# The output projection of a transformer-like trunk in two token halves, with the routing of a mixture of experts reworked

**Trace summary.** One profiled execution on the slowest core, in us unless ns is written; L12 is line 12 of the kernel. 1 busy time (PEld: TensorE's weight loads), 2 busy tenths in 40 slices (PEclk: granted clock), 3 DMA queues, 4 the chain that ended last, 5 costly groups with the idle time before them and its releaser, 6 DMA issues.

```text
span 2527.6 us, 29002 instructions
## 1 busy us (share of the span) xinstructions
PE 2343.1 (93%) x11128; PEld 1945.5 (77%) x11128; DVE 1618.2 (64%) x1412; ACT 1207.0 (48%) x893; POOL 205.8 (8%) x222
## 2 busy tenths in 40 slices
PE   6999999999998999999846999999999999999970
PEld 5888888888887878888635888888888888888860
DVE  7757545713332235542464888888888888888858
ACT  4222122222221233321224777777777777877761
POOL 0000010000000011120141000000000000000005
PEclk9999999999999999999967999999999999999995
DMA  8552743653332445595246999999999999999954
GB/s 261 173 141 93 158 122 104 142 150 97 91 96 83 150 150 174 172 344 194 82 183 258 359 398 387 381 387 380 384 384 390 385 391 389 383 382 393 392 224 178
DMA packets 197097, 630.85 MB, mean 250 GB/s; under 512 B 24828, under 2 KB 115140, under 8 KB 140452
## 3 DMA queue, kind: packets, MB, share of 16 engines
q1 hardware_dynamic: 170180, 528.05, 56.7%
q0 software_dynamic: 17280, 76.64, 10.5%
q10 hardware_dynamic: 9568, 25.19, 2.8%
HBM read 573.52 MB, written 56.31 MB: 249 GB/s over the span
## 4 chain that ended last, share of the span: by engine, by line
PE 86%; DVE 10%; issue 1%; DMA 1%; ACT 1%; POOL 0%; POOLq 0%; ACTq 0%; DVEq 0%
PE dn L118 10%; PE dn L120 10%; PE dn L119 10%; PE dn L1643 10%; PE dn L1645 10%; PE dn L1644 10%; PE ex L118 6%; PE ex L120 6%; PE ex L119 6%; PE dn L1886 1%; PE ex L1644 1%; PE ex L1645 1%; PE ex L1643 1%; DVE wlo L1050 1%; DVE xr L1615 1%
## 5 line engine op out<-in xcount | busy, mean ns | idle before, releaser
L1055 DVE TENSOR_TENSOR mlo<-raw,mhi 128x2048 fp32r<-128x2048 f32 x380 | 855.5, 2288 | 107.6 <-ACT mhi L769 107.1
L769 ACT ACTIVATE mhi<-raw 128x2048 fp32r<-128x2048 f32 x384 | 724.1, 1915 | 125.3 <-PE dn L120 91.8
L1050 DVE TENSOR_TENSOR wlo<-raw,whi 128x2048 fp32r<-128x2048 f32 x104 | 238.4, 2292 | 620.0 <-ACT whi L763 617.1
L763 ACT ACTIVATE whi<-raw 128x2048 fp32r<-128x2048 f32 x104 | 199.2, 1915 | 807.4 <-PE dn L1645 655.0
L1643 PE MATMUL dn<-xT_hi,whi 128*128 128x512 f32 x1024 | 402.2, 393 | 3.3 <-DVE wlo L1050 3.3
L118 PE MATMUL dn<-mhi,xg_hi 128*128 128x512 f32 x1024 | 400.7, 391 | 0.3 <-DVE xg_lo L1565 0.3
L1645 PE MATMUL dn<-xT_hi,wlo 128*128 128x512 f32 x1024 | 399.3, 390 | 0.0
L1644 PE MATMUL dn<-xT_lo,whi 128*128 128x512 f32 x1024 | 399.2, 390 | 0.0
L120 PE MATMUL dn<-mlo,xg_hi 128*128 128x512 f32 x1024 | 398.9, 390 | 0.0
L119 PE MATMUL dn<-mhi,xg_lo 128*128 128x512 f32 x1024 | 398.8, 389 | 0.0
L1643 PEld LDWEIGHTS dn<-xT_hi,whi 128*128 128x128 f32 x1024 | 192.8, 188 | 44.9 <-DVE wlo L1050 3.9
(11 more groups left out here) (366 smaller groups left out, 2488.3 us busy)
## 6 DMA issues: line engine op xcount, KB each, us to landing
raw<-in_w_gate SPq DMA_DIRECT2D x128, 1024.0 KB, 9.3
raw<-in_w_up SPq DMA_DIRECT2D x128, 1024.0 KB, 7.3
raw<-in_w_down SPq DMA_DIRECT2D x128, 1024.0 KB, 8.7
raw<-in_w_in SPq DMA_DIRECT2D x64, 1024.0 KB, 5.8
raw<-in_w_glu SPq DMA_DIRECT2D x16, 1024.0 KB, 5.4
raw<-in_w_o SPq DMA_DIRECT2D x16, 1024.0 KB, 9.7
sg_d<-sgst ACTq DMA_DIRECT2D x32, 256.0 KB, 3.0
raw<-in_w_out_a SPq DMA_DIRECT2D x8, 1024.0 KB, 5.7
```

What stands on the lines that cost most here:

```text
L763: act.activation(whi[:, s % RD, :], raw[:, s, :], ACT.Copy).then_inc(s_hi, 1)
L769: act.activation(mhi[:, i % RM, :], expert_raw(i % RAWM), ACT.Copy).then_inc(s_hi, 1)
L1050: tt(wlo[:, s % RD, :], raw[:, s, :], whi[:, s % RD, :].bitcast(F32), ALU.subtract).then_inc(s_lo, 1)
L1055: tt(mlo[:, i % RM, :], expert_raw(i % RAWM), mhi[:, i % RM, :].bitcast(F32), ALU.subtract)\
```

**Old kernel.**

- time, median of 3 runs (range): 2524.94 us (2524.81 to 2527.3)
- the profiled execution: its time, its span: 2529.26 us, 2527.6 us
- busy: TensorE, VectorE, ScalarE, GpSimd: 2343.1, 1618.2, 1207.0, 205.8 us
- one `w_o` or trunk piece, mean: `hi` on ScalarE, `lo` on VectorE: 1915 ns, 2292 ns
- one 128x512 matmul of the `w_o` stage: from one start to the next: about 0.227 us
- last matmul of `w_o`; first expert matmul: about 1249.5 us; about 1353 us
- granted clock: 1200-1250, 1300-1340, 1360-1380 us: 1.00, 0.50, 1.00

**Computes.**

```python
mixed = sigmoid(g_a) * y_a + sigmoid(g_b) * y_b            # (512, 2048)
x = layer_norm(ALPHA * x + mixed @ w_o, ln1_g, ln1_b)
x = layer_norm(ALPHA * x + moe_ffn(x, ...), ln2_g, ln2_b)

def route(xt, w_router, b_router):
    probs = softmax(xt @ w_router + b_router)              # (512, 16)
    grouped = probs.reshape(-1, 4, 4)
    group_score = sum(top_k(grouped, 2)[0], axis=-1)
    best_group = argmax(group_score)
    top_v, top_i = top_k(grouped[best_group], 2)
    return best_group * 4 + top_i, top_v / sum(top_v)
# moe_ffn: the 1024 token copies are sorted by expert, each expert's segment is padded to
# blocks of 128 rows, and each block runs silu(x @ w_gate[e]) * (x @ w_up[e]) @ w_down[e]
```

**Patch.**

`w_o` is read twice, in 32 pieces instead of 16: pieces 0 to 15 for token tiles 0 and 1 (24 matmuls each), 16 to 31 for tiles 2 and 3. The norm, the transposition and the router product of tiles 0 and 1 are placed between the matmuls of the second half. For all tiles the transposition is made of the normalised rows, gain and bias are applied as the transposed columns are copied out of PSUM, and the rows of tiles 2 and 3 are made by transposing those columns back. The top two are found by comparing all pairs of each group, and ScalarE makes the exponential. The token numbers of the first block are summed by products with a one-hot matrix and go straight into the gather; the scatter to HBM follows it. GpSimd's tensor work on norm and first pieces goes to VectorE and ScalarE. Of the expert pieces, eight instead of twelve are loaded ahead of the first block's rows. The diff, cut to its core:

```diff
-N_U, N_CONV, N_OA, N_G, N_GLU, N_WO = 8, 24, 8, 32, 16, 16
...
-            with sp.Fori(0, N_WO // RAW) as r:
-                for i in range(RAW):
-                    load(Q_WO + r * RAW + i, i, 4, piece_rows(w_o2, 4 * i, 4, r * 512, 512))
+            for half in range(2):
+                with sp.Fori(0, 4) as r:
+                    for i in range(RAW):
+                        load(Q_WO + 16 * half + r * RAW + i, i, 4, piece_rows(w_o2, 4 * i, 4, r * 512, 512))
...
+            sp.wait_ge(s_x1o, X1_OUT)
             for i in range(RAW, 8):
-                load_expert(i, 0)
-            for i in range(RAWM, AHEAD):
-                sp.wait_ge(s_lop, i - RAWM + 1)
                 load_expert(i, 0)
             sp.wait_ge(s_tab, 1)
             sp.wait_ge(s_xg, 16)
             for i in range(8, RAWM):
+                load_expert(i, 0)
+            for i in range(RAWM, AHEAD):
+                sp.wait_ge(s_lop, i - RAWM + 1)
                 load_expert(i, 0)
 
...
-            for i in range(RM):
-                pool.wait_ge(s_hi, Q_MOE + i + 1)
-                pool.tensor_tensor(mlo[:, i, :], expert_raw(i), mhi[:, i, :].bitcast(F32), ALU.subtract)\
-                    .then_inc(s_lop, 1)
...
-            gather(0)
+            pool.wait_ge(s_x1o, X1_OUT)
+            pool.wait_ge(s_bx0, 1)
+            gather_rows(P)
+            pool.wait_ge(s_zero, 16)
+            pool.wait_ge(s_dst, 1)
+            for t in range(TT):
+                for k in range(2):
+                    pool.indirect_dma_start(
...
+            for p in range(14):
+                hi(Q_WO + 18 + p, (p + 2) % RAW)
+                if p == 0:
+                    root(LN0, slice(0, 2))
+                    act.wait_ge(s_g1t, 1)
+                    act.activation(gT1[:], ex[:, 0, 0:2 * KD], ACT.Copy).then_inc(s_g1c, 1)
+                if p == 1:
+                    act.wait_ge(s_ybz, 16 * N_ZERO)
+                    act.wait_ge(s_g1c, 1)
+                    x1T_scalar(0, 0)
+                    x1T_scalar(0, 1)
+                if p == 2:
+                    x1T_scalar(0, 2)
...
+            row_scale(slice(0, 2), LN0 + 1)
+            z_rows(0, LN0 + 1)
+            for p in range(14):
+                lo(Q_WO + 18 + p, (p + 2) % RAW)
+                if p == 0:
+                    z_rows(1, LN0 + 1)
+                if p % 4 == 3:
+                    residual(1, p // 4, wo_banks[p // 4 % 2])
+                if p == 5:
+                    dve.wait_ge(s_lnp[1], 96)
+                    x1_scale(0)
+                if p == 6:
+                    shift_rows(x1, lnb1, 0, TT + 1)
+                if p == 8:
+                    x1_scale(1)
+                if p == 9:
+                    shift_rows(x1, lnb1, 1, TT + 2)
...
+            def ranks_of(values, n, diff, rank):
+
+                shape = [P, n, EP, EP]
+                link(tt(diff, values.unsqueeze(2).to_broadcast(shape), values.unsqueeze(3).to_broadcast(shape),
+                        ALU.subtract))
+                link(tt(diff, diff, tau[:].unsqueeze(1).to_broadcast(shape), ALU.is_gt))
+                link(dve.tensor_reduce(rank, diff, AX.X, ALU.add))
+
             dve.wait_ge(s_const2, 2)
-            for t in range(TT):
-                dve.wait_ge(s_lgx, t + 1)
-                tt(R[:, 0, t, :], sets1[t % 2][:, 0, P:P + E], brb[:], ALU.add).then_inc(s_lgc, 1)
-            dve.wait_ge(s_lgc, TT)
+            dve.wait_ge(s_lgx, TT)
+            logits = ex[:, 0, LGT:LGT + TT * E].rearrange("p (t e) -> p t e", t=TT)
             one = R[:, 1, :, 0]
-            link(dve.tensor_reduce(one, rv(0), AX.X, ALU.max))
-            link(tt(rv(0), rv(0), over_16(one), ALU.subtract))
-            exp_of(rv(2), rv(0), rv(3), rv(4), rv(5), rv(6))
-            link(dve.tensor_reduce(one, rv(2), AX.X, ALU.add))
+            link(dve.tensor_reduce(one, logits, AX.X, ALU.max))
+            tt(rv(0), logits, over_16(one), ALU.subtract).then_inc(s_rel, 1)
+            dve.wait_ge(s_rel, 1)
+            ranks_of(per_group(0), TT * EG, pairs(3, E), per_group(7))
+            dve.wait_ge(s_exp, 1)
+            link(stt(rv(8), rv(7), 2.0, rv(2), ALU.is_lt, ALU.mult))
+            scores = R[:, 9, 0, 0:TT * EG].rearrange("p (t g) -> p t g", g=EG)
+            link(dve.tensor_reduce(scores, rg(8), AX.X, ALU.add))
+            grank = R[:, 11, 0, 0:TT * EG].rearrange("p (t g) -> p t g", g=EG)
+            ranks_of(scores, TT, pairs(10, EG), grank)
+            best = R[:, 12, 0, 0:TT * EG].rearrange("p (t g) -> p t g", g=EG)
+            link(ts(best, grank, 0.0, None, ALU.is_equal))
+            stt(mask[:].rearrange("p t (g e) -> p t g e", e=EP), rg(7), 2.0, over_e(best), ALU.is_lt, ALU.mult)\
+                .then_inc(s_msk, 1)
+            dve.wait_ge(s_rnk, 1)
+            counted = ex[:, 0, RANKS:RANKS + TT * E].rearrange("p (t e) -> p t e", t=TT)
+            key = R[:, 13, 0, 0:TT]
+            link(stt(key, mask[:, :, 0], -1000.0, counted[:, :, 0], ALU.mult, ALU.add))
+            tt(onehot[:], iotam[:].unsqueeze(1).to_broadcast([P, TT, P]), key.unsqueeze(2).to_broadcast([P, TT, P]),
+               ALU.is_equal).then_inc(s_oh, 1)
+            link(stt(rg(16), rg(7), 0.0, over_e(best), ALU.is_equal, ALU.mult))
...
+            def wo_matmuls(half, i, tiles, ks, banks):
+                q = Q_WO + 16 * half + 12 + i
+                h = whi[:, q % RD, :].rearrange("p (k n) -> p k n", k=4)
+                l = wlo[:, q % RD, :].rearrange("p (k n) -> p k n", k=4)
+                for k in ks:
+                    for n in tiles:
+                        kk, tok = 4 * i + k, slice((2 * half + n) * P, (2 * half + n + 1) * P)
+                        mm = tokens_by(pe, bank_of(banks[n]), mx_hi[:, kk, tok], mx_lo[:, kk, tok],
+                                       h[:, k, :], l[:, k, :], kk == 0, kk == KD - 1)
+                return mm
...
+            for p in range(14):
+                c, i = divmod(p, 4)
+                if i == 0:
+                    pe.wait_ge(s_wof, (2, 4, 10, 12)[c])
+                pe.wait_ge(s_lo, Q_WO + 16 + p + 1)
+                wo_matmuls(1, i, range(2), range(4), wo_banks[c % 2]).then_inc(s_used, 1)
+                if p == 0:
+                    pe.wait_ge(s_lnp[1], 96)
+                    pe.wait_ge(s_wof, 8)
+                    pe.transpose(ex[:, 0, 0:2 * KD], gb1n[:], ident[0:2 * KD, 0:2 * KD]).then_inc(s_g1t, 1)
+                if p == 1:
+                    pe.wait_ge(s_z1[0], 1)
+                    x1_transpose(0, 0)
+                    x1_transpose(0, 1)
+                if p == 2:
+                    x1_transpose(0, 2)
+                    pe.wait_ge(s_x1c, 4)
+                    x1_transpose(0, 3)
+                if p == 3:
+                    pe.wait_ge(s_z1[1], 1)
+                    pe.wait_ge(s_x1c, 12)
+                    x1_transpose(1, 0)
+                    x1_transpose(1, 1)
+                    pe.wait_ge(s_g1c, 1)
+                    router_tile(0)
+                if p == 4:
+                    pe.wait_ge(s_x1c, 20)
```

More of the change, by code:

```diff
@@ L80 @@
 LN0 = 2
+LN1 = LN0 + 3
+X1_OUT = 16 * (TT + 1)
 N_PRM = 10
@@ L356, in build_trunk @@
         s_x1t = sem("x1_transposed")
-        s_x1c = sem("x1T_copied")
+        s_x1c = sem("x1T_by_scalar")
+        s_x1v = sem("x1T_by_vector")
+        s_z1 = [sem(f"x1_normalised{i}") for i in range(TT)]
+        s_g1t = sem("ln1_scale_and_bias_transposed")
+        s_g1c = sem("ln1_scale_and_bias_ready")
+        s_bk = sem("x1_rows_back")
+        s_rca = sem("x1_rows_by_scalar")
+        s_rcd = sem("x1_rows_by_vector")
+        s_rel = sem("logits_less_maximum")
+        s_exp = sem("exponentials_ready")
+        s_oh = sem("first_block_slots_marked")
+        s_fst = sem("first_block_tokens_summed")
+        s_bx0 = sem("first_block_tokens_ready")
         s_log = sem("logits_done")
@@ L600, in _ @@
             lk.link(pool.tensor_copy(eio[:, 0, :], RI[:, 0, :]))
[L601 to L602 removed]
             lk.link(pool.iota(RI[:, 2, :], pattern=[[-P, E]], base=P * (E - 1), channel_multiplier=0))
[L604 to L606 removed]
+            lk.link(pool.tensor_copy(eio[:, 1, :], RI[:, 2, :]))
+            lk.link(pool.memset(tau[:], 0.0))
+            lk.link(pool.affine_select(out=tau[:], in_=tau[:], compare_op=ALU.is_gt, fill=-1e-37, base=1,
+                                       pattern=[[-1, EG], [1, EP]], channel_multiplier=0))
+            lk.link(pool.tensor_copy(tp[:, 0:1], tokid[:, 0:1]))
+            for t in range(1, TT):
+                lk.link(pool.memset(tp[:, t:t + 1], float(t * P)))
             for c in range(2):
@@ L929, in _, with x1T_scalar @@
                     act.activation(mx_hi[:, bass.ds(2 * j, 2), :], gm[:], ACT.Copy).then_inc(s_mh, 1)
-            with act.Fori(0, 3) as r:
+            with act.Fori(0, 4) as r:
                 for i in range(4):
                     hi(Q_WO + 4 * r + i + 2, (i + 2) % RAW)
-            hi(Q_WO + 14, 2)
-            hi(Q_WO + 15, 3)
```

(274 more changed lines are left out.)

123 lines of the change are left out of this document (48 added, 75 removed).

**Forecast.** TensorE was taken to set the pace before and after the router. From 2525 us, 64 us less in the gap and about 20 us of cost gave 2481 us; predicted 2480 us, range 2462 to 2500.

**Outcome.** New time over old: 0.9922, so faster.

The changed kernel took 2506.16 us (median of 4, 2505.54 to 2507.0) against 2524.88 us before: ratio 0.9922, 95% interval 0.991 to 0.9934. It is 18.7 us faster, less than half of the 44.9 us forecast, and outside the range that was forecast.

A forecast was written before the change was run, and what follows sets the result against it.

The forecast's parts named there:

- about 17 us (5 and 12): Growth forecast for the w_o stage: 5 us for clearing, about 8 us for transposes and router products, about 4 us for first norm.
- The gap: Between w_o and expert matmuls, where TensorE does little: forecast to shrink from 104 us to 40 us, 64 us less.
- The step that failed: In the w_o stage: doubled w_o reads and first transposed copies meet the clearing of the expert buffer on full DMA queues, 5 us.
- The second step that failed: In the w_o stage: transposes and router products of two tiles add about 8 us, the first norm's delay about 4 us.
- small slips would cost: In the w_o stage: each piece lasts 5.4 us instead of 10.9 us, close above the 4.2 us of its two conversions.
- Fewer expert pieces held ready: Cost term for holding fewer expert pieces ready: 3 us, part of the about 20 us cost.
- The way to a slower kernel: In w_o, conversions and loads of 32 pieces can't keep up: 67 us on top of 20, ending at 2548 us; slower 0.03.

**Why the prediction was right in its direction and wrong in its size.**

The main cause of the measured outcome: the change takes 64 us out of the gap between `w_o` and the experts (103.2 us to 39.1 us from the last `w_o` to the first expert matmul), and the `w_o` stage gives 42 us back (173.9 us to 216.2 us), where about 17 us (5 and 12) was forecast. Of those 42 us, 17.4 us come from the stores that clear 15.7 MB of the expert buffer at the same time: with these stores issued some 500 us earlier, the stage took 198.8 us and the changed kernel 2490.2 us instead of 2506.2 us.

**The gap: right, 64 us forecast and 64.1 us measured.** The forecast gap of 40 us was 39.1 us. Its parts were less exact and cancelled, so the closeness of the sum is partly luck. From the end of the last `w_o` matmul (1289.3 us) to the logits on VectorE (1305.1 us) were 16 us, as forecast. The top two, the ranks and the one-hot products took 6 us instead of 9 us. The gather took 13 us instead of 8 us: it waited until 1313.1 us for the store of the last rows, and then 10.83 us for the rows, where it had taken 5.77 us before. Transposing and splitting them took 4 us instead of 7 us.

**The step that failed: 5 us for the clearing stores, measured 17.4 us.** The forecast saw that the DMA engines were full (share 1.02) while the buffer is cleared and that `w_o` would want twice the rate, but sized the result as a short wait. What counted was cover. Four pieces may be under way; at 10.9 us each (48 matmuls) they hid loads of 15.9 us in the median, at 5.45 us each (24 matmuls) they no longer hid loads of 21.2 us, of which two in the chain took 21 and 31 us. TensorE waited 21.6 us for converted pieces (their `lo` parts), 13.1 us more than with the stores away, and after the two longest waits (6.2 and 4.6 us) some 12 matmuls started 0.43 us apart instead of 0.23 us (granted clock 0.50 and 0.53), about 2.5 us more each time. With the stores away the loads took 5.1 us. In the kernel before, moving the same stores changed nothing (2526.2 us against 2525.6 us), so this is no cost of the clearing by itself but one of its meeting the doubled reads. The other wait that the forecast counted here, of the first transposed copies for the clearing, did not occur: the stores were issued by 1093 us and landed at most 72 us later, and the first copies were made at 1199 us.

The Trainium skill, "DMA: Bandwidth & Descriptors", section "Issuing engines are not separate DMA queues", says that transfers started by different engines run on the same 16 DMA engines and interleave. The traces agree: GpSimd issued the stores, the sync engine the loads, and the loads took 5.1 us in the median without the stores and 21.2 us beside them.

**The second step that failed: 12 us for the rest of the stage, measured 25 us with the clearing away.** The forecast had 8 us for transposes and router products of two tiles and 4 us for the first norm. The transposes and products take about 10.7 us (two router products of 3.60 us and four groups of 8 transposes of 0.87 us); the 8 us came from halving the time of the same work before the change as if it had run at half the clock, while much of it ran faster (the window 1275 to 1300 us was granted 0.85). The norm held TensorE up for only 1.1 us. Missing from the forecast was the start of the stage, where two waits that had been covered came out: TensorE waited 5.7 us for the third piece. 1.4 us of this was VectorE's wait for the residual rows. The other 4.3 us are the piece's two conversions, to `hi` and to `lo`. ScalarE began them only after it had rounded the last columns of the stage's input, for which it had stood idle 7.00 us until VectorE had mixed them; before the change it did the same, but two pieces of 10.9 us hid it. This is read from the traces; no run moved the mixing. The forecast did say that small slips would cost with pieces of 5.4 us, but put no time on it. The slow matmuls after this wait are about 2.6 us more. 1.7 us are a wait at the last two pieces, and the last 3 us or so are small steps that were not traced one by one.

With VectorE's wait for the residual moved as well, the stage took 22.5 us more than before the change, and the kernel 2487.1 us. Moved alone, it gained nothing (2505.0 us), since the next piece was late anyway.

**Fewer expert pieces held ready: forecast 3 us, measured nothing.** From the first expert matmul to the end took 1175.7 us before and 1176.2 us after.

**The way to a slower kernel, conversions and loads that can't keep up, came true in small part.** The loads were late while the buffer was cleared. The conversions alone cost the 4.3 us at the start; with the clearing away TensorE was then busy for all of 1100 to 1150 us.

**What to carry to other kernels.**

A load that is hidden is hidden by the time of the work queued ahead of it. When each piece's work is halved, so is its cover; compare the time from issue to landing in the stretch where it is worst, not its median over the kernel, with buffers times time per piece, less the conversions that come between landing and use.

A background transfer that costs nothing can become the limit when the stage around it asks for more. Move it to a stretch in which the DMA engines are half idle; here that was worth 16 us. TensorE lost nothing where the stores went, and in the kernel before the move changed nothing (2526.2 us against 2525.6 us).

When a forecast takes a wait off the chain, also list every wait that was covered before and ask if it still is. In this stage there were three: the loads beside the clearing stores, the residual rows, and the conversion of the third piece behind the last mixing of the input. The first cost 17.4 us, the other two 5.7 us of waiting together.

**What the runs showed of the hardware that was not expected.**

The gather of the first block's 128 rows took 10.83 us from issue to landing, against 5.77 us before the change, with no more rows to bring. In the window from 1300 to 1325 us the DMA share was 0.66 at 264 GB/s, as expert pieces were being loaded, where it had been 0.16 at 51 GB/s around the gather before (1325 to 1350 us). That these loads slowed it was not tested.

The long gaps cost more than their waits. After TensorE had waited 6.2 us for the third piece of `w_o`, its matmuls started 0.43 us apart from 1090 to 1095 us, at a granted clock of 0.50, and then again 0.23 to 0.24 us apart. After waits of 1.2 to 2.2 us in the same stage they did not slow down in this way, and the granted clock stayed at 1.00.

While both kinds of transfer were under way (1090 to 1165 us, DMA engines full), the stores from GpSimd's queue took 68.5% of the engines' time and moved 16.93 MB, the loads from the sync engine's queue 34.1% and 9.70 MB, at nearly the same number of packets (4401 and 4887).
